# A decoder block on eight cores: norm broadcasts, a first tap and own columns on ScalarE, small copies on GpSimd, panels and output scaling rearranged

**Profiler page.** One profiled execution on the slowest core, in us unless ns is written; L12 is line 12 of the kernel. 1 busy time (PEld: TensorE's weight loads), 2 busy tenths in 40 slices (PEclk: granted clock), 3 DMA queues, 4 the chain that ended last, 5 costly groups with the idle time before them and its releaser, 6 DMA issues.

```text
span 442.2 us, 7083 instructions; the slowest of 8 cores (437.5 to 442.2 us)
## 1 busy us (share of the span) xinstructions
PE 424.6 (96%) x2795; PEld 382.9 (87%) x2795; DVE 349.0 (79%) x555; ACT 275.4 (62%) x415; POOL 49.6 (11%) x50
## 2 busy tenths in 40 slices
PE   7998999998999999999999999999999999997992
PEld 5786677784777789999999999999999999997992
DVE  2783977999989999777999889888888655575545
ACT  3667699893097586577677666666666444455532
POOL 0002113227953000000000000000000001000000
PEclk9999999998999999999999999999999999999897
DMA  8999897029534900144555555455555666666002
GB/s 172 329 303 339 245 327 262 1 80 300 190 89 153 302 6 1 47 144 106 169 204 190 182 177 179 173 171 180 182 190 190 203 189 186 191 192 187 0 1 95
DMA packets 20913, 75.50 MB, mean 171 GB/s; under 512 B 2320, under 2 KB 2704, under 8 KB 20624
## 3 DMA queue, kind: packets, MB, share of 16 engines
q1 hardware_dynamic: 20880, 75.05, 53.5%
HBM read 73.99 MB, written 1.05 MB: 170 GB/s over the span
## 4 chain that ended last, share of the span: by engine, by line
PE 58%; DVE 15%; DMA 11%; POOL 6%; SPq 4%; ACT 3%; issue 1%; DVEq 0%; ACTq 0%
PE ps L467 55%; DMA I<-x_rows 4%; POOL X L953 4%; DMA rows<-x_rows 4%; DVE X L1053 3%; DMA raw<-panels 3%; DVE S L1086 2%; POOL xs L961 2%; PE ps L586 2%; SPq L398 1%; SPq L390 1%; DVE I L1077 1%; DVE xlo L1152 1%; DVE I L1064 1%; SPq L413 1%
## 5 line engine op out<-in xcount | busy, mean ns | idle before, releaser
L467 PE MATMUL ps<-Uhi,whi 128*128 128x258 f32 (+1 forms) x416 | 118.3, 284 | 0.0
L467 PE MATMUL ps<-Ulo,whi 128*128 128x258 f32 (+1 forms) x416 | 118.3, 284 | 0.0
L467 PE MATMUL ps<-Uhi,wlo 128*128 128x258 f32 (+1 forms) x416 | 117.8, 283 | 0.0
L996 DVE TENSOR_TENSOR wlo<-raw,whi 128x1024 fp32r<-128x1024 f32 x76 | 90.9, 1221 | 25.9 <-ACT whi L713 25.2
L713 ACT ACTIVATE whi<-raw 128x1024 fp32r<-128x1024 f32 x76 | 79.1, 1052 | 23.6 <-PE ps L467 20.8
L467 PEld LDWEIGHTS ps<-Uhi,wlo 128*128 128x128 f32 x416 | 78.9, 190 | 0.0
L467 PEld LDWEIGHTS ps<-Uhi,whi 128*128 128x128 f32 x416 | 78.8, 189 | 0.1
L467 PEld LDWEIGHTS ps<-Ulo,whi 128*128 128x128 f32 x416 | 78.7, 189 | 0.1
L467 PE MATMUL ps<-Fhi,wlo 128*128 128x256 f32 x192 | 53.8, 280 | 0.0
L467 PE MATMUL ps<-Fhi,whi 128*128 128x256 f32 x192 | 53.6, 279 | 0.0
L467 PE MATMUL ps<-Flo,whi 128*128 128x256 f32 x192 | 53.6, 279 | 0.0
(11 more groups left out here) (161 smaller groups left out, 769.8 us busy)
## 6 DMA issues: line engine op xcount, KB each, us to landing
raw<-panels SPq DMA_DIRECT2D x80, 512.0 KB, 4.3
whole<-panels SPq DMA_DIRECT2D x19, 512.0 KB, 9.7
xraw<-x_chunks SPq DMA_DIRECT2D x12, 512.0 KB, 10.2
opening<-first SPq DMA_DIRECT2D x7, 512.0 KB, 13.5
rows<-x_rows SPq DMA_DIRECT2D x6, 512.0 KB, 17.1
R<-x_rows SPq DMA_DIRECT2D x3, 512.0 KB, 19.5
S<-x_rows SPq DMA_DIRECT2D x3, 512.0 KB, 20.3
xs<-x_own SPq DMA_DIRECT2D x1, 1096.0 KB, 13.7
```

Of the source, the lines that this page charges most:

```text
L467: mm = pe.matmul(out, w, x, start=first and i == 0, stop=last and i == 2)
L996: v.tensor_tensor(low(n)[:], raw[slot(n)][:], f32(high(n)[:]), ALU.subtract).then_inc(panel_lo, 1)
```

**Old kernel.**

- time, median of three runs: 443.04 us (442.11 to 444.21)
- profiled execution, its own time: 444.02 us
- its span (slowest core): 442.2 us
- spans of the eight cores: 437.5 to 442.2 us
- granted TensorE clock by core: 0.986 to 0.994
- busy: PE, DVE, ACT, POOL: 424.6, 349.0, 275.4, 49.6 us

**Task.**

```python
u = rms_norm(x, g_mix)
z_lru, z_gate, z_pool = split(u @ w_in)            # 512 columns each
xc = causal_dwconv(z_lru, w_conv_lru, b)           # 4 taps
r, i = sigmoid(xc @ w_a + b_a), sigmoid(xc @ w_x + b_x)      # block diagonal, 8 heads
a = exp(-8 * r * softplus(-lam))
y_lru = scan(a, sqrt(1 - a * a) * i * xc) * gelu(z_gate)
y_pool = (causal means over 2, 4, 8, 16 rows - z_pool) @ w_pool   # then bias and scale
h = x + concat(y_lru, y_pool) @ w_out
up = causal_dwconv(rms_norm(h, g_ffn) @ w_up, w_conv_ffn)    # 3 taps, 2 x 3072 columns
h = h + (gelu(up[:, :3072]) * up[:, 3072:]) @ w_down
h = h + sigmoid(rms_norm(h, g_ple) @ w_ple_gate + b) * (p @ w_ple_proj)
out = rms_norm(h, g_final)
```

**Modification.** The copies of the norm factors out of PSUM for chunks 1 to 3, the first tap of the last chunk and the scaling of the core's own x columns go to ScalarE. The state and halo copies go from VectorE to GpSimd. TensorE's order changes: half of projection (1, 1) goes ahead of the row statistics of chunk 0, and in the last turn projection (3, 1) and half of (3, 3) go ahead of the gates. On VectorE, ZPS is made ahead of a scan, and the own gate ahead of a gate input. The first four panels of the last matrix are loaded and split among the panels of the down matrix. ScalarE scales each output tile by its column's gain once H is done; the last multiplication by the norm is done two tiles at a time, in four stores instead of five.

```diff
--- before.py
+++ after.py
@@ -52,6 +52,8 @@
 BANK = 512
 UP_SLOTS = 3
 
+PG_SOON = 2
+
 COLS = {}
 
 
@@ -72,8 +74,9 @@
 PANELS = ([("P", i) for i in range(PIECES)] + [("G", i) for i in range(PIECES)] + [("pp", 0), ("pool",)]
           + [("out", half, i) for half in range(2) for i in range(DT // 2)] + [("pp", 1)]
           + [(name, q) for q in range(FT) for name in ("gate", "val")]
-          + [("down", m, i) for m in range(DT) for i in range(FT // DT)]
-          + [("pg", m) for m in range(DT)])
+          + [key for m in range(DT) for key in [("down", m, i) for i in range(FT // DT)]
+             + ([("pg", m - PG_SOON)] if 0 <= m - PG_SOON < DT // 2 else [])]
+          + [("pg", m) for m in range(DT // 2, DT)])
 AT = {key: n for n, key in enumerate(PANELS)}
 PG_AHEAD = DT // 2
 NATIVE = AT["gate", 0]
@@ -91,8 +94,9 @@
             steps += [("L", 1, 0), ("stat", 0), ("L", 1, 1), ("L", 1, 2), ("stat", 1), ("gates", 0, 0), ("gates", 0, 1),
                       ("L", 1, 3)]
         else:
-            steps += [("L", t, 0), ("stat", t), ("gates", t - 1, 0), ("L", t, 1), ("L", t, 2), ("gates", t - 1, 1),
-                      ("L", t, 3)]
+            steps += [("L", t, 0), ("stat", t)]
+            steps += [("gates", 1, 0), ("L", 2, 1)] if t == 2 else [("L", 3, 1), ("gates", 2, 0)]
+            steps += [("L", t, 2), ("gates", t - 1, 1), ("L", t, 3)]
     steps += [("P", 0), ("gates", CHUNKS - 1, 0)] + [("P", i) for i in range(1, PIECES)] + [("gates", CHUNKS - 1, 1)]
     steps += [("G", i) for i in range(PIECES)]
     steps += [("pool", m) for m in range(GROUPS)] + [("pp", m) for m in range(DT // 2)]
@@ -282,6 +286,7 @@
         panel_hi = sem("panel_hi")
         out_hi_done, out_lo_done, po_raw, po_hi, y_raw, y_hi = (sem("out_hi"), sem("out_lo"), sem("po_raw"), sem("po_hi"), sem("y_raw"),
                                                         sem("y_hi"))
+        h_scaled = sem("h_scaled")
         x_first_lo, w_begun = sem("x_first_lo"), sem("w_begun")
         panel_lo = sem("panel_lo")
         wl_hi_done, wl_lo_done, x_hi_done, x_lo_done = sem("wl_hi"), sem("wl_lo"), sem("x_hi"), sem("x_lo")
@@ -291,6 +296,8 @@
                                                          sem("rstd_ready"))
         pe_step = sem("pe_step")
         z_ready, tapped, xc_ready = sem("z_ready"), sem("tapped"), sem("xc_ready")
+        last_tapped = sem("last_tapped")
+        state_kept, halo_kept = sem("state_kept"), sem("halo_kept")
         gates_read, root_ready, decay_ready, gated = sem("gates_read"), sem("root_ready"), sem("decay_ready"), sem("gated")
         tanh_done = sem("tanh_done")
         scanned = sem("scanned")
@@ -314,21 +321,30 @@
             return col("ffn", (2 * q + stream) * (FFN_TAPS + 1) + t)
 
         def slot(n):
-            return (n - NATIVE) % RING
+            return (n - NATIVE) % RAW_RING
 
         def ahead(n):
 
-            return AT["pg", 0] <= n < AT["pg", 0] + PG_AHEAD
+            return PANELS[n][0] == "pg" and PANELS[n][1] < PG_AHEAD
+
+        in_ring = [n for n in range(NATIVE, len(PANELS)) if not ahead(n)]
 
         def high(n):
-            return pg_hi[n - AT["pg", 0]] if ahead(n) else whi[slot(n)]
+            return pg_hi[PANELS[n][1]] if ahead(n) else whi[in_ring.index(n) % RING]
 
         def low(n):
-            return pg_lo[n - AT["pg", 0]] if ahead(n) else wlo[slot(n)]
+            return pg_lo[PANELS[n][1]] if ahead(n) else wlo[in_ring.index(n) % RING]
 
         def home_free(n):
 
-            return PANEL_END[n - RING - (PG_AHEAD if n >= AT["pg", 0] else 0)]
+            return PANEL_END[in_ring[in_ring.index(n) - RING]]
+
+        def next_panels(n):
+
+            r = in_ring.index(n) + RING
+            if r >= len(in_ring):
+                return []
+            return list(range(in_ring[r - 1] + 1, in_ring[r] + 1))
 
         def first_x(k):
             return opening[:, DT + 2 * k * CHUNK:DT + (2 * k + 1) * CHUNK]
@@ -374,10 +390,10 @@
 
         LAST = CHUNKS - 1
         TURN = DT // 2
-
-        first_pg = AT["pg", 0]
-        DOWN_PANELS = [[AT["down", m, i] + RING for i in range(FT // DT)] for m in range(DT - 2)]
-        DOWN_PANELS += [list(range(first_pg - 2, first_pg + 3)), list(range(first_pg + 3, first_pg + DT - 1))]
+        OUT_PIECES = [(0, 2), (2, 4), (4, 6), (6, 8)]
+
+        DOWN_PANELS = [[n for i in range(FT // DT) for n in next_panels(AT["down", m, i])] for m in range(DT)]
+        DOWN_PANELS[DT - 1].remove(AT["pg", DT - 1])
         OUT_ORDER = [GROUPS + g for g in range(GROUPS)] + list(range(GROUPS))
 
         block = ctx.enter_context(nc.Block())
@@ -445,11 +461,10 @@
                 whole_panel(n)
             for n in range(NATIVE + RAW_RING, len(PANELS)):
                 panel(n)
-            pieces = [(0, 2), (2, 4), (4, 6), (6, 7), (7, 8)]
-            for begin, end in pieces:
-                sync.wait_ge(out_ready, end)
+            for piece, (begin, end) in enumerate(OUT_PIECES):
+                sync.wait_ge(out_ready, piece + 1)
                 sync.dma_start(out_d[:, begin:end, :], OUT[:, begin:end, :]).then_inc(written, 16)
-            sync.wait_ge(written, 16 * len(pieces))
+            sync.wait_ge(written, 16 * len(OUT_PIECES))
 
         @block.tensor
         def _(pe):
@@ -538,8 +553,9 @@
                     mm = recurrent(0, m, k)
                 step(mm, "L", 0, m)
             projection(1, 0)
+            projection(1, 1, range(DT // 2))
             row_stat(0)
-            projection(1, 1)
+            projection(1, 1, range(DT // 2, DT))
             projection(1, 2)
             row_stat(1)
             gates(0, 0)
@@ -549,11 +565,20 @@
             for t in range(2, CHUNKS):
                 projection(t, 0)
                 row_stat(t)
-                gates(t - 1, 0)
-                projection(t, 1)
+                if t == 2:
+                    gates(t - 1, 0)
+                    projection(t, 1)
+                else:
+                    projection(t, 1)
+                    gates(t - 1, 0)
                 projection(t, 2)
-                gates(t - 1, 1)
-                projection(t, 3)
+                if t == 2:
+                    gates(t - 1, 1)
+                    projection(t, 3)
+                else:
+                    projection(t, 3, range(DT // 2))
+                    gates(t - 1, 1)
+                    projection(t, 3, range(DT // 2, DT))
 
             def by_panel(name, i, first, width):
 
@@ -749,10 +774,34 @@
                 act.wait_ge(row_squared, (t + 1) * ROWS)
                 a.activation(row_root[t], row_ss[t], ACT.Sqrt, bias=eps_t, scale=1.0 / D).then_inc(row_rooted, 1)
 
+            def rstd_out(t):
+                act.wait_ge(pe_step, STEP["stat", t])
+                if t >= 2:
+                    act.wait_ge(z_ready, PAIRS * (t - 1))
+                a.activation(rstd[t % 2][:], ps[:, stat_bank(t), :], ACT.Copy).then_inc(rstd_ready, 1)
+
+            def own_scaled():
+                act.wait_ge(xs_in, 16)
+                for k in range(DT):
+                    a.activation(xs[:, k, :], xs[:, k, :], ACT.Copy, scale=col("g_mix", k)).then_inc(xs_scaled, 1)
+
+            def last_conv_begun(p):
+
+                act.wait_ge(z_ready, PAIRS * LAST + p + 1)
+                act.wait_ge(gated, PAIRS * (LAST - 2) + p + 1)
+                for j in range(2):
+                    m = 2 * p + j
+                    for s in range(CHUNK // SEG):
+                        at_seg = m * SEGS + LAST * (CHUNK // SEG) + s
+                        a.activation(X[LAST % 2][p][:, j, s * SEG:(s + 1) * SEG],
+                                     Z[p][:, j, HALO_LRU + s * SEG:HALO_LRU + (s + 1) * SEG], ACT.Identity,
+                                     bias=bias_seg[:, at_seg:at_seg + 1], scale=col("w_lru", LRU_TAPS * m + LRU_TAPS - 1)
+                                     ).then_inc(last_tapped, 1)
+
             def sigmoids(t, p):
                 act.wait_ge(pe_step, STEP["gates", t, p])
                 if t >= 2:
-                    act.wait_ge(scanned, PAIRS * (t - 2) + p + 1)
+                    act.wait_ge(state_kept, PAIRS * (t - 2) + p + 1)
                 elif t == 1:
 
                     act.wait_ge(row_squared, (2 + p) * ROWS)
@@ -803,13 +852,20 @@
             row_roots(1)
             act.wait_ge(sp_done, 1)
             for t in range(1, CHUNKS):
+                if t == 1:
+                    row_squares(2, 0, 2)
+                rstd_out(t)
                 if t + 1 < CHUNKS:
-                    row_squares(t + 1, 2 if t == 2 else 0)
+                    row_squares(t + 1, 2)
                     row_roots(t + 1)
+                if t == LAST:
+                    own_scaled()
                 sigmoids(t - 1, 0)
                 tanhs(t - 1, 0)
                 if t + 1 < CHUNKS:
                     x_high(t + 1)
+                else:
+                    last_conv_begun(0)
                 sigmoids(t - 1, 1)
                 tanhs(t - 1, 1)
```

(94 more changed lines are left out.)

**Estimate beforehand.** TensorE sets the time, so savings elsewhere count only where it stops; 1.0 + 3.6 + 3.8 + 0.5 = 8.9 us on the slowest core, reduced to 8.0, gives 435.0 us, range 431.0 to 440.0.

**Effect.** Run time went down by 1.2%.

| | before | after |
|---|---|---|
| time, median | 443.27 us | 437.61 us (437.32 to 437.99) |
| ratio, 95% interval | | 0.9878 [0.9857, 0.9898] |
| profiled execution, its own time | 444.02 us | 437.32 us |
| its spans, by core | 437.5 to 442.2 us | 432.7 to 435.2 us |
| granted TensorE clock by core | 0.986 to 0.994 | 0.993 to 0.997 |

The change takes 5.66 us off the median. The slowest core of the profiled execution was core 0 before and is core 5 after.

A forecast was written before the change was run, and what follows sets the result against it.

The forecast's parts named there:

- Filling the wait for the row statistics: Chunk 0: half a projection ahead of the row statistics fills TensorE's 2.0 us wait; counted 1.0 us, as VectorE sets the pace.
- The gates of the last turn: Third turn: a whole projection ahead of the gates removes 1.84 us waiting for Z and 1.78 us of lost clock; 3.6 us.
- The spread panels: Before the last matrix: earlier split removes the 2.3 us wait for Ulo; faster products and norm sums give 1.5 us more.
- The lack of panels: Down stage, four panels a tile, outruns the loads; TensorE stops, clock falls, about 446 us; slower had chance 0.04.
- The output: At the end: eight output multiplications of 0.40 us become four wide ones; less a larger last store, 0.5 us.
- The sum of 8.9 us: Gain on the slowest core: 1.0 (row statistics) + 3.6 (gates) + 3.8 (last matrix) + 0.5 (output).
- The allowance of 0.9 us: Cut from 8.9 to 8.0 us, as quick cores have less to lose and ScalarE's added work may open small waits.
- the first term: Chunk 0: filling TensorE's wait for the row statistics, counted 1.0 us.
- the other three: Last-turn gates 3.6 us, wait and clock around the last matrix 3.8 us, output at the end 0.5 us.

**Why the prediction was right about the sign and the range, and where its sum went wrong.**

The forecast was 435.0 us, 8.0 us faster; measured were 437.61 us, 5.66 us faster. The main cause of the gain is the mixing stage, by both halves of the change together: TensorE's new order, and the changes on the other engines (work taken off VectorE and GpSimd, VectorE's own new order). This stage, from the row statistics of chunk 0 to the first product of the output matrix, went from 130.07 to 126.25 us (means over the cores). With TensorE's old order put back alone it took 128.80 us and the kernel 440.94; with the new order alone, in the kernel before, it took 128.93 us and the kernel 442.11 (443.3 on that chip without it). The second cause is the spread panels: put back alone, the kernel took 439.61 us.

The halves act in different places. Up to the row statistics of the last chunk, 2.32 us were gained: the new order alone gained 1.31 there, and the other engines' changes alone nothing (61.76 us against 61.45). Behind them, 1.50 us were gained, all of it by the other engines' changes: with the old order put back this part took 67.04 us (67.12 with the new one), with the new order alone 68.79 (68.62 before). Which of these changes did it, the moved work or VectorE's order, was not tested apart.

Point by point:

- **Filling the wait for the row statistics, forecast 1.0 us.** The wait was 2.0 us on the core that was read (core 0, the slowest before), but 1.5 to 3.9 over all cores. The gates of chunk 0 came 11.35 us after the statistics began instead of 13.70, so the fill gained 2.35 us at that place. This term was too small. That VectorE sets how much of it lasts was right: with the new order alone the gates came as early, but TensorE then waited 1.1 to 1.2 us for the norm factors that VectorE copied, and only 1.1 us reached the output matrix. The change gives that copy to ScalarE, and this wait is gone.
- **The gates of the last turn, forecast 1.84 us of wait for Z, VectorE's normed input of the recurrence, and 1.78 us of clock.** This step failed. The wait did go, but not by the projection put ahead of the gates: with TensorE's old order put back, six of the eight cores did not wait there either (0.5 and 0.9 us on the other two), and with the new order alone a wait of 1.6 us came at the next chunk's gates instead. And from the last turn's row statistics to the output matrix the stretch shrank by only 1.5 us on average, and by 1.84 on the core that was read. Only that core had the slow gates (5.37 us, at a granted clock of 0.52 between 104 and 106 us; about 3.67 us on the other seven). And even there the slow gates did not lengthen the stretch by 1.8: it took 68.96 us on that core against 68.59 on another, because TensorE's wait for G, the core's own gate, behind it was 0.2 us on the one and 1.6 us on the other. The lost clock had been paid out of a wait that was coming anyway. So the two numbers could not be added, and the wait for G, which the slowest core hardly showed, was left out of the sum.
- **What took the rest of that term back.** At the end of the mixing stage TensorE waits for VectorE, in the changed kernel 0.7 us for G and 1.0 us for Ylo, the low part of the output matrix's input; before, seven cores waited 1.6 us for G and none for Ylo. VectorE needs 23.6 us without a break from its first work on the last P products (the products that feed the pooling) to the first Ylo. The change put the gate's multiplication ahead of a gate input; that this shortens the wait for G and adds the one for Ylo is read from the order of the instructions, not tested alone. With the last turn's second gates moved ahead of a whole projection, VectorE's 3.6 us of idle time ahead of that chain fell to 0.9, but 2.2 us of waiting came at the start of the chain instead, and the output matrix began only 0.2 us earlier (0.4 us counted from the last row statistics). Moving two splits of 1.2 us out of the chain as well cut TensorE's waits there from 1.4 us to 0.3, and this stretch by 1.3 us.
- **The spread panels, forecast 2.3 us of wait and 1.5 us of clock.** The mechanism was right: the last tile of H, from which the low part Ulo of the last matrix's input is made, stood behind a burst of splits. On the core that was read, the two stretches around the last matrix went from 262.41 to 258.18 us, 4.2 us. Over all cores it was 1.74 us, so the term was too large for the mean, since the wait was up to 2.3 us and the clock fell on two of the eight cores only, those that had waited 2.3 and 1.9 us. There the norm sums and products behind the wait took 21.1 us instead of 19.54. The granted clock on the core that was read was 0.50, the lower of the two levels (1.2 of 2.4 GHz), from 410 to 413 us; on a core that had waited 1.6 us it stayed at 1.00. The lack of panels that was named as the way to a slower kernel did not come: the products from the output matrix on run through in all eight cores.
- **The output, forecast 0.5 us.** VectorE's saving came, its multiplications went from 3.26 to 2.50 us, but the gain at the end did not: the last stretch, from the first matmul of the last norm, went from 11.69 to 11.61 us. From VectorE's last multiplication to the end it took 3.51 us instead of 2.83. In the traces of their slowest cores the stores landed 3.2 us after their issue instead of 2.3, but that is not shown to come from the change: with the output left as before and only TensorE's order new, the stores took 2.8 to 3.1 us and the last stretch 12.11, and with the new output and TensorE's old order the stores took 2.4. With the last store cut in two, as before, the halves still took 2.9 us and the last stretch was 12.06 us, in one run. The page "DMA: Bandwidth & Descriptors" of the Trainium skill, section "Anatomy of one DMA — SWDGE (gpsimd) path", puts about 2 us of each transfer issued from GpSimd down as fixed, whatever its size. These stores are issued from SyncE; the trace of the cut store agrees in that half the bytes landed only 0.1 us sooner. Why the stores of one execution land later than those of another is not settled.
- **The total.** The sum of 8.9 us was made for one core, and that core did gain 442.2 - 434.0 = 8.2 us. In part that is luck: 1.0 us of it lies ahead of the row statistics of chunk 0, where no term of the sum lies. And it was the slowest core of an execution that took 444.02 us, above the median, and the time after is set by whichever core is slowest then (435.2). The eight cores gained 5.86 us on average. The allowance of 0.9 us for this was too small. On average the first term was 1.3 us too small and the other three together 4.6 us too large, so the errors in part cancel.

**What to carry to other kernels.**

Waits that one core shows can be added only if no later wait would have covered them: read the same list of waits on a fast core as well, and look for the wait that is long there and short on the slow one. Where two engines are both nearly full, a new order for one and less work for the other are worth little apart (1.1 and 1.3 us of the mixing stage here) and more together (3.8); test the halves before crediting one, and compare them part by part, as one place can owe its gain to one half alone. When a wait moves to the next step of the same chain, find the stretch that runs without a break and take work out of that stretch.

**What the runs showed of the hardware.**

GpSimd and VectorE slow each other where they overlap. VectorE's and GpSimd's timelines of the kernel before, core 5, show it:

```profile
59.72 4.63 DVE L1152 TENSOR_TENSOR xlo<-xraw,xhi 128x1024 fp32r<-128x1024 f32 x4 [3.54 <-ACT xhi L739]
...
131.11 1.47 DVE L1077 TENSOR_TENSOR I<-I,S 128x1024 f32<-128x1024 f32 x1
...
142.14 1.23 DVE L1077 TENSOR_TENSOR I<-I,S 128x1024 f32<-128x1024 f32 x1
```

```profile
56.28 2.17 POOL L953 TENSOR_SCALAR X<-Z,par,bias_seg 128x256 f32<-128x256 f32 x4 [9.44 <-DVE Z L1038]
...
118.67 4.55 POOL L953 TENSOR_SCALAR X<-Z,par,bias_seg 128x256 f32<-128x256 f32 x4
128.54 6.90 POOL L953 TENSOR_SCALAR X<-Z,par,bias_seg 128x256 f32<-128x256 f32 x4 [5.33 <-DVE Z L1038]
```

The four first taps on GpSimd from 128.54 us take 6.90 us beside VectorE's products and scans; four of the same size take 2.17 us at 56.28, while VectorE is idle, and 4.55 at 118.67, beside VectorE for most of that time. VectorE's product at 131.11 us, inside the longest ones, takes 1.47 us; the same instruction takes 1.23 when GpSimd is idle. So what moved from GpSimd to ScalarE also gave VectorE some time back: in the changed kernel, where GpSimd has no such taps beside it, the same product takes 1.22 us (at 129.48). The page "SBUF — State Buffer" of the Trainium skill, section "SBUF: two separate sides", calls the port pair that the two share an exclusive lock, taken among others by a VectorE instruction with two SBUF inputs against a GpSimd one that reads SBUF. The rows agree that such pairs hinder each other; whether by a lock or by sharing they do not tell.
